# Seven products of half blocks instead of eight for the values of latent and context

## What was changed

With the token rows cut into halves of the contraction and each weight block into quarters, the 2 x 2 block product is formed of seven products (Strassen's) instead of eight. Each product is 2 x 4 matmuls with 256 moving columns. GpSimd makes five sums of token halves once (1024 elements a partition each) and five sums of weight quarters for each of the four blocks; VectorE adds each product from PSUM (four `MB` buffers in turn) to one or two of the four result quarters, and now has three or four taps of the convolution behind each product. The first two products also bring the bias. A sum of weights for the next block is made in the buffer that the same sum of this block leaves free. Four of the five sums lie in bay 2 of the ring, so that the loads of this stage turn over two bays. The two last taps, and the reduction behind the convolution, move behind the first block of `g`.

```diff
-ROUNDS = {"mix1": (0, 1, 2), "moe0": (4, 2, 3, 6, 5, 0, 1, 7), "mix2": (0, 1, 2, 4), "moe1": (7, 0, 3, 6, 1, 2, 4, 5)}
+ROUNDS = {"mix1": (1, 2, 0), "moe0": (4, 1, 3, 6, 5, 2, 0, 7), "mix2": (0, 1, 2, 4), "moe1": (7, 0, 3, 6, 1, 2, 4, 5)}
-EARLY_BAYS = (0, 1, 2, 4, 5)
+EARLY_BAYS = (0, 1, 2, 4, 5, 0, 1, 2, 0, 1, 2, 0, 1, 0, 1, 0)
+SUM_BAY = 2
...
-                       ("q", 2, ["cm8"]), ("v", 4, ["tm8c", "tm8"]), ("ada", 8, ["ada"]), ("g", 4, ["tm8"]), ("gates", 4, ["cm8"]),
+                       ("q", 2, ["cm8"]), ("v", 4, ["seven"]), ("ada", 8, ["ada"]), ("g", 4, ["tm8"]), ("gates", 4, ["cm8"]),
...
+        u_sums = [kw, Pc] + [extra[:, D * i:D * (i + 1)].rearrange("p (a n) -> p a n", a=4) for i in range(3)]
+        w_sums = [ring[:, SUM_BAY, D * i:D * (i + 1)].rearrange("p (a n) -> p a n", a=4) for i in range(4)] + [raw]
...
+        def seven_wait(eng, b, p):
+            if p == 6:
+                eng.wait_ge(job_done, J["v", b, 0]["i"] + 1)
+            else:
+                eng.wait_ge(seventh, 6 * b + p + 1)
+        def quarters(b):
+            W = bays[loads[J["v", b, 0]["w"]]["bay"]].rearrange("p (k n) -> p k n", n=512)
+            return W[:, 0:4, 0:256], W[:, 0:4, 256:512], W[:, 4:8, 0:256], W[:, 4:8, 256:512]
+        lat1, lat2, ctx1, ctx2 = uT[:, 0:4, :], uT[:, 4:8, :], ucT[:, 0:4, :], ucT[:, 4:8, :]
...
+            pool.wait_ge(u_ready, 3)
+            pool.wait_ge(u_second, 2)
+            for out, x, y, op in zip(u_sums, (ctx1, lat1, lat1, ctx1, lat2), (ctx2, lat2, ctx2, lat1, ctx2),
+                                     (ALU.add, ALU.add, ALU.add, ALU.subtract, ALU.subtract)):
+                nc.gpsimd.tensor_tensor(out, x, y, op).then_inc(sums_made, 1)
+            job_wait(pool, J["q", 0, 0])
+            for b in range(4):
+                w_wait(pool, J["v", b, 0]["w"])
+                B11, B12, B21, B22 = quarters(b)
+                for i, (x, y, op) in enumerate(((B12, B22, ALU.subtract), (B21, B11, ALU.subtract), (B11, B22, ALU.add),
+                                                (B11, B12, ALU.add), (B21, B22, ALU.add))):
+                    if b:
+                        seven_wait(pool, b - 1, i + 2)
+                    elif i == 4:
+                        pool.wait_ge(rope_done, 4)
+                    nc.gpsimd.tensor_tensor(w_sums[i], x, y, op).then_inc(sums_made, 1)
+                if b:
+                    pool.wait_ge(seven_kept, 7 * b)
+                    bias_row(b + 1)
...
             for b in range(4):
-                job(J["v", b, 0])
-                job(J["v", b, 1])
+                seven_products(b)
+            def seven_products(b):
+                B11, _, _, B22 = quarters(b)
+                made = len(u_sums) + len(w_sums) * b
+                for p, (x, y, sums) in enumerate(((u_sums[0], B11, 1), (u_sums[1], B22, 2), (lat1, w_sums[0], made + 1),
+                                                  (ctx2, w_sums[1], made + 2), (u_sums[2], w_sums[2], made + 3),
+                                                  (u_sums[3], w_sums[3], made + 4), (u_sums[4], w_sums[4], made + 5))):
+                    n = 7 * b + p
+                    if p == 0:
+                        w_wait(pe, J["v", b, 0]["w"])
+                    pe.wait_ge(sums_made, sums)
+                    if n >= 4:
+                        pe.wait_ge(seven_kept, n - 3)
+                    for t in range(LT):
+                        for k in range(4):
+                            ins = pe.matmul(MB[n % 4][:, t, :], x[:, k, t * P:(t + 1) * P], y[:, k, :], start=k == 0, stop=k == 3)
+                    ins.then_inc(job_done if p == 6 else seventh, 1)
...
                     pe.wait_ge(pair_free[j["pair"]], j["use"] + 1)
+                    pe.wait_ge(seven_kept, 26)
...
-            for h in range(2):
-                decay(h)
-                context_decay(h)
+            def add_product(b, p):
+                n = 7 * b + p
+                seven_wait(dve, b, p)
+                M = MB[n % 4][:, :, :]
+                at = lambda i: slice(512 * b + 256 * i, 512 * b + 256 * (i + 1))
+                lat, ctx = [Vt[:, :, at(i)] for i in range(2)], [Vct[:, :, at(i)] for i in range(2)]
+                bias = [biasr[:, b % 2, 256 * i:256 * (i + 1)].unsqueeze(1).to_broadcast([P, LT, 256]) for i in range(2)]
+                if p < 2:
+                    dve.wait_ge(bias_full[b % 2], 16 * (b // 2 + 1))
+                    plus, minus = ((ctx[0], bias[0]), (ctx[1], bias[1])) if p == 0 else ((lat[1], bias[1]), (lat[0], bias[0]))
+                    V_.tensor_tensor(plus[0], M, plus[1], ALU.add)
+                    ins = V_.scalar_tensor_tensor(minus[0], M, -1.0, minus[1], ALU.mult, ALU.add)
+                else:
+                    for out in ((lat[1], ctx[1]), (ctx[0], lat[0]), (lat[0], ctx[1]), (ctx[1],), (lat[0],))[p - 2]:
+                        ins = V_.tensor_tensor(out, out, M, ALU.add)
+                say(dve, ins, seven_kept, n + 1)
+            step = 9 * A_JOB
             for b in range(4):
-                with_bias(J["v", b, 0], b, Vct[:, :, b * 512:(b + 1) * 512])
-                convolve((9 + 2 * b) * A_JOB, (10 + 2 * b) * A_JOB)
-                with_bias(J["v", b, 1], b, Vt[:, :, b * 512:(b + 1) * 512])
-                convolve((10 + 2 * b) * A_JOB, (11 + 2 * b) * A_JOB)
+                for p in range(7):
+                    add_product(b, p)
+                    taps = 3 if p < 2 or b == 3 and p > 4 else 4
+                    convolve(step, step + taps)
+                    step += taps
+                if b < 2:
+                    for h in range(2):
+                        (decay, context_decay)[b](h)
...
+                if b == 0:
+                    convolve(step, DT * TAPS)
```

More of the change, by code:

```diff
@@ L115, in make_jobs @@
                     jobs.append(dict(src=src, b=b, kind=kind, half=half, w=len(loads), i=len(jobs), pair=dense % 2, use=dense // 2))
-                    dense += src != "ada" or b < 4 or b == 11
+                    dense += (src != "ada" or b < 4 or b == 11) and src != "v"
                 loads.append(dict(src=src, b=b, bay=bay_of(phase)))
@@ L122, in make_jobs @@
         x["nth"], x["prev"] = len(before), before[-1] if before else None
+    last_v = next(w for w, x in enumerate(loads) if (x["src"], x["b"]) == ("v", 3))
+    next(x for x in loads[last_v + 1:] if x["bay"] == SUM_BAY)["prev"] = last_v
     return jobs, {(j["src"], j["b"], j["half"]): j for j in jobs}, loads, last_of
@@ L293, in build @@
         lg_args, lg_exps = sem("lg_args"), sem("lg_exps")
-        sig_ready, raw_swapped, rope_done = sem("sig_ready"), sem("raw_swapped"), sem("rope_done")
+        sig_ready, rope_done = sem("sig_ready"), sem("rope_done")
+        sums_made, seventh, seven_kept = sem("sums_made"), sem("seventh"), sem("seven_kept")
         bias_full = [sem("bias_full0"), sem("bias_full1")]
@@ L469, in _, with bias_row @@
             job_wait(pool, J["glu", 0, 0])
[L470 to L475, removed]
+            def bias_row(n):
                 pool.dma_start(biasr[:, n % 2, :], a["bias_rows"][:, n * 512:(n + 1) * 512].partition_broadcast(P)
                                ).then_inc(bias_full[n % 2], 16)
+            bias_row(0)
+            bias_row(1)
+            pool.wait_ge(u_ready, 3)
[17 more added lines that the diff above has]
+                    bias_row(b + 1)
+            pool.wait_ge(seven_kept, 28)
+            bias_row(5)
+            for n in (6, 7):
+                j = J["g", n - 6, 0]
+                pool.wait_ge(pair_free[j["pair"]], j["use"] + 1)
+                bias_row(n)
             pool.wait_ge(moe[0]["rows"], 1)
@@ L544, in raw_copy @@
                 nc.scalar.activation(swapped[0:64], raw[64:128], ACT.Copy)
-                nc.scalar.activation(swapped[64:128], raw[0:64], ACT.Copy).then_inc(raw_swapped, 1)
+                nc.scalar.activation(swapped[64:128], raw[0:64], ACT.Copy).then_inc(sig_ready, 1)
             for r, (src, b, bias) in enumerate((("k", 0, "b_k"), ("k", 1, "b_k"), ("q", 0, "b_q"), ("q", 1, "b_q"))):
@@ L903, in mix_head @@
                     pe.wait_ge(o_kept, h - 1)
-                elif h == 0:
-                    j = J["v", 3, 1]
-                    pe.wait_ge(pair_free[j["pair"]], j["use"] + 1)
+                else:
+                    pe.wait_ge(seven_kept, 28)
                 o, q = MB[2 + h % 2], 2 * (h % 2)
@@ L1354, in rope @@
                 cos4, sin4 = (cst(n, L).unsqueeze(1).to_broadcast([P, 4, L]) for n in ("cos", "sin"))
-                dve.wait_ge(raw_swapped, r + 1)
+                dve.wait_ge(sig_ready, 4 + r + 1)
                 V_.tensor_tensor(Eqd[:, :, :], raw[:, :, :], cos4, ALU.mult)
@@ L1387, in context_decay @@
                 V_.tensor_tensor(Eqd[:, q:q + 2, :], Eqd[:, q:q + 2, :], Eqb[:, q:q + 2, :], ALU.add)
-            for h in range(2):
-                decay(h)
-                context_decay(h)
-            for b in range(4):
```

(15 more changed lines are left out.)

## The program it belongs to

```python
u_ctx = _modulate(h_ctx, csh_m, csc_m)                        # 256 x 1024
kv = u_ctx @ p['w_in'][:, K_OFF:G_OFF] + p['b_in'][K_OFF:G_OFF]
v_c = kv[..., RET_QK:].reshape(b_, -1, RET_HEADS, RET_V_DIM)  # 256 x 2048, from the context
u_lat = _modulate(h_lat, sh_m, sc_m)                          # 256 x 1024
q, k, v, g, glu, gates = _split_proj(u_lat @ p['w_in'] + p['b_in'])   # v: 256 x 2048
o, _, _ = _retention_bidir(q, k, v, lg_f, lg_b, s_f, s_b)
mix = _merge_branches(o, g, glu, gates, p)                    # a convolution of 31 taps is one branch
```

## Baseline

| | before |
|---|---|
| time, median of 3 (lowest to highest) | 1511.73 us (1511.61 to 1511.84) |
| profiled execution: its own time | 1514.14 us |
| its span | 1512.3 us |
| PE busy | 1463.0 us (97%) |
| DVE busy | 490.9 us (32%) |
| ACT busy | 226.7 us (15%) |
| POOL busy | 17.8 us (1%) |
| chain that ended last | PE 83%, DMA 15%, DVE 1%, issue 1% |

### One profiled run, no edit

One profiled execution on the slowest core, in us unless ns is written; L12 is line 12 of the kernel. 1 busy time (PEld: TensorE's weight loads), 2 busy tenths in 40 slices (PEclk: granted clock), 3 DMA queues, 4 the chain that ended last, 5 costly groups with the idle time before them and its releaser, 6 DMA issues.

```text
span 1512.3 us, 19230 instructions
## 1 busy us (share of the span) xinstructions
PE 1463.0 (97%) x8282; PEld 941.3 (62%) x8282; DVE 490.9 (32%) x1060; ACT 226.7 (15%) x438; POOL 17.8 (1%) x38
## 2 busy tenths in 40 slices
PE   8999999999999999999999998999999999999996
PEld 6888644564688887555555444445788886455542
DVE  1637866643102135223222121214223252211122
ACT  1210300231213004201111010112121022111011
POOL 0000000000000010000000000000010000000000
PEclk9999999999999999999999999999999999999999
DMA  9623322583434486999999999997564747999985
GB/s 388 271 86 112 112 83 105 184 317 132 156 127 163 169 354 241 371 427 428 427 426 427 428 427 428 428 421 322 144 224 158 281 167 289 429 426 428 427 336 249
DMA packets 36184, 435.42 MB, mean 288 GB/s; under 512 B 4336, under 2 KB 5752, under 8 KB 9736
## 3 DMA queue, kind: packets, MB, share of 16 engines
q1 hardware_dynamic: 33264, 427.89, 69.6%
q0 software_dynamic: 1664, 4.52, 0.8%
q10 hardware_dynamic: 1176, 1.84, 0.8%
HBM read 431.61 MB, written 2.62 MB: 287 GB/s over the span
## 4 chain that ended last, share of the span: by engine, by line
PE 83%; DMA 15%; DVE 1%; issue 1%; ACT 0%; SPq 0%; POOL 0%; DVEq 0%; POOLq 0%
PE PP L794 26%; PE PP L1069 17%; PE PP L805 12%; PE PP L1084 9%; PE MB L1053 5%; DMA ZC<-in_w_moe 5%; PE PP L832 4%; DMA RA<-in_w_moe 2%; DMA ring<-in_w_moe 2%; DMA Vc<-in_w_moe 2%; DMA uT<-in_w_moe 2%; PE PP L1045 1%; DMA Vc<-in_w_ada 1%; PE MB L910 1%; PE PP L783 1%; PE MB L896 1%
## 5 line engine op out<-in xcount | busy, mean ns | idle before, releaser
L794 PE MATMUL PP<-uT,ring 128*128 128x256 f32 x960 | 208.8, 379 | 0.0
L794 PEld LDWEIGHTS PP<-uT,ring 128*128 128x128 f32 x960 | 182.0, 190 | 25.1 <-issue 0.5
L805 PE MATMUL PP<-ring,uT 128*128 128x512 f32 x288 | 125.1, 593 | 0.0
L1335 DVE SCALAR_TENSOR_TENSOR ZC<-ZC,vec 128x256 f32<-128x256 f32 x240 | 116.4, 485 | 8.6
L1069 PE MATMUL PP<-ring,const 128*64 128x256 f32 x992 | 112.1, 380 | 5.1 <-DMA ring<-in_w_moe 4.8
L1053 PE MATMUL MB<-V 64*128 64x512 f32 x400 | 112.4, 640 | 1.7 <-DVE V L1718 0.9
L1697 DVE TENSOR_SCALAR V<-V 128x1 f32<-128x1 f32 x50 | 7.7, 154 | 309.2 <-PE PP L1069 309.2
L1069 PEld LDWEIGHTS PP<-ring,const 128*64 128x64 f32 x992 | 72.2, 137 | 49.0 <-issue 11.6
L805 PEld LDWEIGHTS PP<-ring,uT 128*128 128x128 f32 x288 | 54.4, 190 | 67.6 <-issue 67.6
L1712 DVE SCALAR_TENSOR_TENSOR V<-V 128x256 f32<-128x256 f32 x100 | 48.5, 485 | 108.7 <-PE MB L1053 94.0
L1084 PE MATMUL PP<-ring,const 128*64 128x512 f32 x336 | 76.7, 598 | 0.1
(11 more groups left out here) (399 smaller groups left out, 1641.9 us busy)
## 6 DMA issues: line engine op xcount, KB each, us to landing
ring<-in_w_moe SPq DMA_DIRECT2D x54, 2048.0 KB, 18.7
RA<-in_w_moe SPq DMA_DIRECT2D x22, 2048.0 KB, 16.0
ZC<-in_w_moe SPq DMA_DIRECT2D x22, 2048.0 KB, 17.4
KQ<-in_w_moe SPq DMA_DIRECT2D x18, 2048.0 KB, 18.7
Vc<-in_w_moe SPq DMA_DIRECT2D x17, 2048.0 KB, 18.4
extra<-in_w_moe SPq DMA_DIRECT2D x17, 1792.0 KB, 16.5
ring<-in_w_ada SPq DMA_DIRECT2D x11, 2048.0 KB, 8.4
ring<-in_w_gates SPq DMA_DIRECT2D x7, 2048.0 KB, 7.8
```

Source lines behind the costliest of these rows:

```text
L794: ins = pe.matmul(out[:, c, :], W[:, k * width + at:k * width + at + P], X[:, k, :], start=k == 0, stop=k == K - 1)
L805: ins = pe.matmul(out[:, 2 * t:2 * t + 2, :].rearrange("p a n -> p (a n)"), X[:, k, t * P:(t + 1) * P], W[:, k * 512:(k + 1) * 512], start ...
L1335: ins = V_.scalar_tensor_tensor(conv[:, t, :], zpad[:, t, k:k + L], tap, conv[:, t, :], ALU.mult, ALU.add)
```

## A guess before measuring

The prediction took TensorE to set the pace in the stage of the values, busy for all of 111.5 us. From 1511.7 us it took 13.8 saved and added 2 at the stage's ends: 1500 us, range 1496 to 1527.

## Timing with the edit

Run time went up by 1.5%.

| | before | after |
|---|---|---|
| time, median of 4 (lowest to highest) | 1511.78 us (1511.61 to 1513.39) | 1535.91 us (1534.00 to 1536.38) |
| ratio to before, 95% interval | | 1.0153 (1.0140 to 1.0166) |
| profiled execution: its own time | 1514.14 us | 1536.02 us |
| its span | 1512.3 us | 1534.2 us |
| DVE busy | 490.9 us (32%) | 553.1 us (36%) |

The account below looks back on a forecast made before the run.

Parts of the forecast that it names:

- 13.8 us that seven products save on TensorE: Stage of the values: eight jobs take TensorE 111.2 us, seven products 97.4 us, so 13.8 us leave the path.
- 2 us at the ends of the stage: Stage of the values: 2 us given back at its two ends, since VectorE starts late but TensorE may run four products ahead.
- VectorE must keep up within 97.4 us: Stage of the values: VectorE's taps, additions and decays must fit the 97.4 us TensorE needs for seven products.
- a sum of 88 us: VectorE's work in the stage of the values: 102 taps 53 us, 48 additions 31 us, decays some 4 us.
- the other side: Stage of the values: GpSimd's 20 weight sums, 50 us, hold up taps some 30 us; about 1526 us, four chances in ten.
- The rival's price: Stage of the values with taps held up: VectorE needs about 126 us instead of 111.5, time about 1526 us; four chances in ten.
- 8 for the late start: Start of the stage of the values: VectorE begins some 8 us late, behind the last rotation.
- The term for TensorE: Stage of the values: 448 instructions of 217 ns, 97.4 us, replace 256 of 434 ns, 111.2 us; saves 13.8 us.
- The sums of GpSimd were in time: Stage of the values: a GpSimd sum takes about 2.5 us, five take 12.6 us of a block's 24 us, in time.

## Review

### Why the prediction was wrong

The prediction was 1500 us, faster, from 13.8 us that seven products save on TensorE, less 2 us at the ends of the stage; the kernel took 1535.91 us against 1511.78.

**The main cause.** GpSimd's additions of weight quarters held up VectorE's instructions that read both inputs from SBUF, the taps of the convolution above all. From 150 to 310 us this cost VectorE 32 us: 139 taps took 674 ns in the mean instead of 485 (26.3 us), four decays 1731 ns instead of 744 (3.9 us), three sums of decays 1363 instead of 692 (2.0 us). VectorE became the pace of the stage, TensorE waited for its PSUM, and the gain turned into a loss. When most taps read one of their inputs from a copy in PSUM instead of SBUF, with five copies added and no work taken away, they took 484 ns beside the same GpSimd sums, and the ratio to before went from 1.0153 to 0.9989.

**The step that failed** is "VectorE must keep up within 97.4 us", answered with a sum of 88 us that counted VectorE's own work alone. The size of that work was right: from the first product's addition at 186.44 us to the first head at 300.09 it needed 113.7 us, of which about 24 were hold-up, so 90 of work. Without the 32 us of hold-up VectorE would have been done some 99 us after the stage's start instead of 131.5, an estimate from these rows: 12 to 13 us sooner than before, about the gain that was forecast. The hold-up was left out of the sum and put down as the other side, at four chances in ten. The rows of before could not settle it, as the prediction said; but a program of GpSimd's sums was to run for 50 us beside a chain of taps with two SBUF inputs, and nothing in them spoke for an overlap free of charge either. The Trainium skill, SBUF — State Buffer, section Who interferes with whom, states that such an instruction contends with a GpSimd one that reads SBUF and not with one that only writes it; the runs here agree: unused GpSimd additions put beside the taps of the kernel before cost VectorE 2.0 us each, unused GpSimd writes nothing.

**The rival's price was too small.** For the case that the taps are held up, the prediction had 88 us of work, 8 for the late start and 30 of hold-up, 126 us for the stage, and 1526 us. VectorE was done 131.5 us after the stage's start, which is the same sum with each term some 2 us larger. The late start was 10 us already in the kernel before (the last rotation ended at 177.95 us, the stage began at 168.20), the work 90, the hold-up 32. Of the hold-up 8 us fell ahead of the stage: the 21 taps in the jobs of q took 18.99 us instead of 10.9, so that the first addition came 18 us into the stage. In the kernel before the same point came after 111.9 us (280.10), 19.6 us sooner. Another 2.8 us, which the prediction did not have, are TensorE's clock: behind the 6.0 us wait for the first head it stood at half speed. From the second head's scores to the first head's products it took 6.5 us (301.53 to 308.04) instead of 3.7 (281.54 to 285.29 in the kernel before). After, then before:

```profile
301.53 2.04 PE L957 MATMUL MB<-KQ,Kc 128*128 128x256 f32 x4 [6.01 <-DVE small L1493]
303.37 1.91 PE L957 MATMUL MB<-KQ 128*128 128x256 f32 x4
...
308.04 1.13 PE L970 MATMUL MB<-V,small 128*128 128x256 f32 x4
...
301.00:304.00 3.00, 2.47 (x6) 2.05 (x7) 1.79 (x3) 1.14 (x3) 0.00 (x0) 0.50 1.00 425
304.00:307.00 3.00, 3.00 (x15) 0.95 (x18) 1.44 (x3) 1.46 (x3) 0.00 (x0) 0.50 0.41 171
...
281.54 1.10 PE L896 MATMUL MB<-KQ,Kc 128*128 128x256 f32 x4 [1.58 <-DVE small L1412]
...
285.29 1.13 PE L910 MATMUL MB<-V,small 128*128 128x256 f32 x4
```

(Timeline of PE after, then two rows of busy time by engine with the granted clock behind them: 0.50, the lower of its two levels, 1.2 GHz; last the timeline of PE before.) The sum 19.6 + 2.8 = 22.4 us compares with 21.9 us between the profiled executions.

**What was right.** The term for TensorE: with all taps moved away from GpSimd's sums, except one behind each product, the products took 96.7 us (predicted 97.4) and the kernel 1500.21 us against 1512.22, a ratio of 0.9921 (0.9905 to 0.9938). That is the size that was forecast, but for another order of the work than the one predicted. The sums of GpSimd were in time, 2.35 to 2.6 us each, and TensorE waited for none. With fewer taps moved, those ahead of the stage left in place, the ratio was 0.9966: one wait of 5.3 us at the fifth product took most of what was missing, and went when those taps were moved too.

**Help that costs more than the work.** With the weight sums on VectorE, 24.2 us of work more for the engine that sets the pace, the kernel took 1524.71 us, ratio 1.0078: quicker than with GpSimd making them.

### What to carry to other kernels

Work moved to GpSimd was not free beside VectorE instructions that read two operands from SBUF, and not always beside one that reads a single operand. Go through VectorE's instructions in the stretch one by one, and count each overlapping GpSimd addition as time of VectorE (here 2.0 us of 2.5). Where the overlap can't be avoided, one operand in PSUM avoided the hold-up here, and so did moving the two-operand work into another stage; the chain of short taps lost most, 26 of the 32 us. When an engine with slack is given new work in a stage, its start matters as much as its sum: what it still owes from the stage ahead is part of the bill.

### What the runs showed of the hardware that was not expected

- Beside the taps the hold-up was nearly one-sided. A GpSimd addition of 1024 elements took 2.35 us alone and up to 2.83 us beside work of VectorE, and five in a row beside taps 12.6 us, while the taps stretched from 485 to as much as 2751 ns. Each tap waits for the one before, and GpSimd's next addition seems to get in at the gap; no run tests that by itself. Beside VectorE instructions of 1024 elements both lost: with the taps moved away, four additions took 11.25 us (3.34 the longest) and the three instructions of a rotation 1.97, 3.37 and 3.26 us instead of 1.22. The Trainium skill, SBUF — State Buffer, section SBUF: two separate sides, says that whichever of the two starts first goes on and the other waits for its end; the trace agrees in that a tap waited for up to one addition (2751 - 485 = 2266 ns). It does not agree for the first tap told of next, which stood through the ends of four additions.
- A single SBUF input can be held up too, and for longer. A `tensor_scalar` of 256 elements that took 0.41 us in the kernel before took 8.88 us, to 0.15 us behind the end of the last of four additions that followed each other. Copies from SBUF to PSUM, which also have one input there, were not held up: 459 ns beside a GpSimd sum as without one. Why the two differ, no run here shows.
- An operand in PSUM removed the hold-up of the taps, and their length stayed the same: 484 ns a tap against 485 with both operands in SBUF and GpSimd idle. It was not free: four copies of 286 columns into PSUM took 1.94 us, and the first tap of a block took 543 ns from PSUM instead of 413.
- Writes of GpSimd, ten of 0.95 us each in a row, cost the taps beside them nothing (8.30 us for sixteen).
